# Expert rows of a mixture-of-experts stage: two loads of 64 partitions become one of 128

## Chip, cores and metric

One core of a Trainium2 chip. The metric is device microseconds of one execution. "TensorE" does matmuls, "ScalarE" and "VectorE" elementwise work, "GpSimd" small work and indirect transfers; "SyncE" (SP) only issues transfers here. Transfers are carried out by 16 DMA engines that all queues share.

## What is computed

A decoder trunk of two layers over 512 tokens of width 1024, in float32. Layer 0 mixes tokens with an RWKV-7 recurrence and a causal pooling, layer 1 with differential attention. After each of them stands a mixture of experts: the router picks one of 4 groups and then 2 of its 8 experts for each token, and the result is added to the residual. Cut to the part that matters:

```python
def expert_block(args):
    xb, e = args
    return (jax.nn.silu(xb @ w_gate[e]) * (xb @ w_up[e])) @ w_down[e]
# w_gate, w_up: 32 experts x 1024 x 512; w_down: 32 x 512 x 1024
y = yp[dest] * wt_s[:, None]
out = jnp.zeros((n_tok, D)).at[tok_s].add(y)
```

## The kernel before

**Rows of experts.** For each layer l, GpSimd scatters the normed token rows into a table xp in device memory ("expert_rows", line 148), 64 slots (TB, line 46) to each of 32 experts, with indirect transfers (line 2275). Experts with more than 64 tokens spill into extra blocks of 64 behind the main 2048 slots; a loop on each engine works them off at the end (lines 1122, 1690, 2108 and 2284; its row load is line 2286, to rows[0]). The sizes are fixed: 32 main blocks always run.

**One expert.** The function experts(l) stands once for each engine and is written as steps, one per expert e, with par = e % 2 naming the double buffers. The 64 rows (256 KB) are loaded into rows[par], a tile of 64 partitions x 1024 (line 499; both buffers lie on partitions 0 to 63, one behind the other along the free dimension). TensorE transposes them in 8 pieces (block_transposes, lines 1002 to 1007), ScalarE copies the result to xT[par] (block_copy, line 2030). TensorE multiplies with gate (line 1013) and up (line 1014), the two halves of one bank; ScalarE and VectorE form the hidden block (lines 2027, 1611, 1614), which lies on partitions 64 to 127; TensorE transposes it (lines 1019, 1021), ScalarE copies it, TensorE multiplies with down (line 1027). ScalarE and VectorE split the output into a rounded part and a rest (lines 2036, 1617), and TensorE spreads it to the tokens with one-hot matrices (combined, line 1035), from where VectorE adds it to x_sb with the expert's weight (line 1626).

**Weights.** 6 MB for each expert, in six transfers of 1 MB on SP's queue (load_half, line 605), into six slots of 2 MB, three for each parity. A half matrix is asked for as soon as TensorE has finished with that half of the slot's last user, so two experts' weights are on the way or in place. gate_up waits for the first halves, does four of eight pieces, waits for the second halves (line 1057) and does the rest.

**Order of the work.** TensorE's step e is: gate_up(e); combine(e-2) for two tiles; transposed(e+1); down(e-1); the hidden transposes of e; combine(e-2) for the other tiles (lines 1089 to 1100). ScalarE's step e is:

```python
tanh(e, par)
if not last:
    xround(e + 1, 1 - par)
if rows_left:
    load_rows(e + 3, 1 - par)
if not first:
    eround(e - 1, 1 - par)
hround(e, par)
```

xround waits for TensorE's transposes of e+1 (semaphore block_transposed) and copies them; the row load issued right behind it (line 2066, on ScalarE's queue) overwrites the buffer that these transposes have read. transposed(e) on TensorE waits for the load on the semaphore of its buffer, rows_loaded0 or 1. The loads of experts 0 and 1 are issued once all rows are dispatched, that of expert 2 after xround(0), and the rest from the steps.

Of the kernel before, what the change touches and what calls it, by code (L numbers as in the profile page):

```python
# [29 lines left out]
D = 1024  # L30
# [15 lines left out]
TB = 64  # L46
# [99 lines left out]
def build(nc, a, consts, ropes, out):  # L146
    at, _ = constant_table()
    xp = nc.dram_tensor("expert_rows", [SLOTS, D], F32, kind="Internal").ap()
    ctx = ExitStack()
    with ctx:  # L150
# [3 lines left out]
        def sem(name):  # L154
            return ctx.enter_context(nc.semaphore(name))
# [4 lines left out]
        def twice(name, n):  # L160

            with nc.sbuf_tensor(name + "_r", [P, n], F32R) as r:
                pass
            return sb(name, [P, n]), r
# [4 lines left out]
        S2, S2r = twice("scratch", 9 * SLAB)  # L169
# [14 lines left out]
        def bank(i):  # L184
            return bank_pair[i // 2][:, i % 2, :]

        def K(name, rows=P):
            return cst[0:rows, at[name][0]:at[name][1]]

        ident = K("ident")  # L190
# [133 lines left out]
        s_slot = sem("slots_made")  # L324
        s_disp = sem("rows_dispatched")

        s_rows = [sem(f"rows_loaded{i}") for i in range(2)]
        s_xt = sem("block_transposed")
        s_xr = sem("block_copied")
        s_up = sem("gate_up_mm")  # L330
# [23 lines left out]
        def wait_extra(eng, l, what, b, i=0):  # L354

            name, per, at_ = EXTRA_MARKS[what]
            eng.wait_ge(s_ov[l][name], b * per + at_ + i)
# [138 lines left out]


        o = 2 * UNIT
        rows = [S2[0:TB, o + D * i:o + D * i + D] for i in range(2)]
        o += 2 * D  # L500
        x_at = o
        o += 4 * NC * TB
# [36 lines left out]
        o = 2 * UNIT  # L539
# [25 lines left out]
        GU, HTB, YB, XTB = bank(0), bank(1), bank(2), bank(3)  # L565
# [135 lines left out]
        def _(pe):  # L701
# [100 lines left out]
            for j in range(NPAIR):  # L802
                ins = pe.matmul(bank(0)[0:H, :], K("head_sel")[:, H * j:H * j + H], rk_tmp[:, j, :], start=(j == 0), stop=(j == 3))
# [18 lines left out]
            for g in range(16):  # L822
# [3 lines left out]
                for j in range(NPAIR):  # L826
                    ins = pe.transpose(bank(g % 8)[:, P * j:P * j + P], arr[:, j, P * q:P * q + P], ident)
# [140 lines left out]
            for j in range(NPAIR):  # L968
                pe.wait_ge(s_gna, j + 1)
                ins = pe.matmul(bank(0)[0:H, :], K("head_sel")[:, H * j:H * j + H], yc_sq[:, T * j:T * j + T], start=(j == 0), stop=(j == 3))  # L970
# [30 lines left out]

            def block_transposes(par):
                cut = rows[par].rearrange("p (q c) -> p c q", c=NC)
                pe.matmul(XTB[:, 0:TB], cut[:, 0, :], ident[0:TB, 0:TB], start=True, stop=True)
                for c in range(1, NC):
                    ins = pe.transpose(XTB[:, TB * c:TB * c + TB], cut[:, c, :], ident[0:TB, 0:TB])  # L1006
                return ins

            def mm_in(o_, par, gate_w, up_w, lo=0, hi=NC):
# [28 lines left out]
            def experts(l):  # L1038
                B = EXPERTS * l

                def transposed(e, par, n):

                    pe.wait_ge(s_rows[par], 16 * (16 * l + n + 1))
                    if not (isinstance(e, int) and e == 0):
                        pe.wait_ge(s_xr, B + e)
                    block_transposes(par).then_inc(s_xt, 1)
# [42 lines left out]
                def step(e, par, n, behind=2, last=False):  # L1089

                    gate_up(e, par, n)
                    if behind == 2:
                        combine(e - 2, par, (0, 1))
                    if not last:
                        transposed(e + 1, 1 - par, n + 1 if par == 1 else n)
                    if behind >= 1:
                        down(e - 1, 1 - par, n if par == 1 else n - 1)
                    hidden_turned(e, par)
                    if behind == 2:
                        combine(e - 2, par, (2, 3))  # L1100

                pe.wait_ge(s_dg, l + 1)
                for half in range(2):
                    ins = pe.matmul(bank67[:, half, :], K("ones"), slot_diag[:, 512 * half:512 * half + 512], start=True, stop=True)
# [15 lines left out]
                n = pe.value_load(extra_tab[0:1, 0:1], min_val=0, max_val=EXTRA)  # L1120
# [140 lines left out]
            for half in range(2):  # L1261
                ins = pe.matmul(bank67[:, half, :], K("ones", 1), fn_row[:, 512 * half:512 * half + 512], start=True, stop=True)
# [548 lines left out]
        def _(act):  # L1811
# [213 lines left out]
            def tanh_half(par):  # L2025

                return act.activation(th[par], GU[0:TB, :], ACT.Tanh, scale=0.5)  # L2027

            def block_copy(par):
                return act.activation(xT[par], XTB.rearrange("p (c t) -> p c t", c=NC), ACT.Copy)  # L2030

            def hidden_copy(par):
                return act.activation(hT[par], HTB[:, 0:4 * TB].rearrange("p (c t) -> p c t", c=4), ACT.Copy)  # L2033

            def expert_rounded(par):
                return act.activation(eR[par], YB, ACT.Copy)  # L2036

            def experts(l):
                B = EXPERTS * l
                act.wait_ge(s_rt, 2 * l + 1)  # L2040
                gd = S2[:, rt0 + 16 + 128 + 4:rt0 + 16 + 128 + 4 + 16]
                act.activation(gd, gd, ACT.Exp).then_inc(s_re, 1)
                act.wait_ge(s_rt, 2 * l + 2)
                e2 = S2[:, e2_at:e2_at + 4]
                act.activation(e2, e2, ACT.Exp).then_inc(s_re, 1)

                def xround(e, par):
                    act.wait_ge(s_xt, B + e + 1)
                    if not (isinstance(e, int) and e <= 1):
                        act.wait_ge(s_up, B + e - 1)  # L2050
                    block_copy(par).then_inc(s_xr, 1)

                def hround(e, par):
                    act.wait_ge(s_ht, B + e + 1)
                    if not (isinstance(e, int) and e <= 1):
                        act.wait_ge(s_down, B + e - 1)
                    hidden_copy(par).then_inc(s_hr, 1)

                def tanh(e, par):
                    act.wait_ge(s_up, B + e + 1)  # L2060
                    if not (isinstance(e, int) and e <= 1):
                        act.wait_ge(s_h1, B + e - 1)
                    tanh_half(par).then_inc(s_th, 1)

                def load_rows(e, par):
                    act.dma_start(rows[par], xp[bass.ds(TB * e, TB), :]).then_inc(s_rows[par], 16)

                def eround(e, par):
                    act.wait_ge(s_down, B + e + 1)
                    if not (isinstance(e, int) and e <= 1):  # L2070
                        act.wait_ge(s_cm, 4 * (B + e - 1))
                    expert_rounded(par).then_inc(s_er, 1)

                act.wait_ge(s_disp, 16 * 2 * NT * (l + 1))
                load_rows(0, 0)
                load_rows(1, 1)

                act.wait_ge(s_sb, l + 1)
                act.activation(slot_row, bank67.rearrange("p a b -> p (a b)"), ACT.Copy).then_inc(s_sfb, 1)

                def step(e, par, first=False, last=False, rows_left=True):

                    tanh(e, par)
                    if not last:
                        xround(e + 1, 1 - par)
                    if rows_left:
                        load_rows(e + 3, 1 - par)
                    if not first:
                        eround(e - 1, 1 - par)
                    hround(e, par)  # L2090

                xround(0, 0)
                load_rows(2, 0)
                step(0, 0, first=True)
                step(1, 1)
                step(2, 0)
                with act.Fori(1, EXPERTS // 2 - 2) as i:
                    step(2 * i + 1, 1)
                    step(2 * i + 2, 0)
                step(EXPERTS - 3, 1, rows_left=False)  # L2100
                step(EXPERTS - 2, 0, rows_left=False)
                step(EXPERTS - 1, 1, last=True, rows_left=False)
                eround(EXPERTS - 1, 1)
                v = s_ov[l]

                act.wait_ge(s_down, B + EXPERTS)
                n = act.value_load(extra_tab[0:1, 0:1], min_val=0, max_val=EXTRA)
                with act.If(n > 0):
                    with act.Fori(0, n) as b:
                        wait_extra(act, l, "xt", b)  # L2110
                        block_copy(0).then_inc(v["act"], 1)
                        wait_extra(act, l, "up", b)
                        tanh_half(0).then_inc(v["act"], 1)
                        wait_extra(act, l, "ht", b)
                        hidden_copy(0).then_inc(v["act"], 1)
                        wait_extra(act, l, "down", b)
                        act.wait_ge(s_cm, 4 * (B + EXPERTS))
                        expert_rounded(0).then_inc(v["act"], 1)
                        wait_extra(act, l, "er", b)
                if l == 0:  # L2120
                    router_weights(1)
# [218 lines left out]
```

## Time and profile before

| | us |
|---|---|
| median of 3 runs (lowest, highest) | 1864.18 (1861.59, 1865.84) |
| profiled execution | 1855.11 |
| its span, first to last instruction | 1853.3 |
| TensorE busy in the span | 1616.4 (87%) |
| VectorE, ScalarE, GpSimd busy | 895.1, 404.1, 167.2 |
| mean granted TensorE clock | 0.945 of full speed |
| moved by the DMA engines | 486.24 MB, mean 262 GB/s |

The expert stage of layer 0 lies at about 416 to 930 us of the span, that of layer 1 at 1290 to 1836. The profile gives, for each engine and source line, busy time and what ended the waits before it; the chain that ended last is followed back from the last instruction to what released it, step by step. A piece "DMA x<-y" in that chain is time from the issue of a transfer to its landing, in which an engine waited for it. Matmul times overlap, as they are pipelined.

### The profile page before, as it was taken

How to read it: one execution, taken by the hardware profiler on the slowest of the kernel's cores; microseconds unless marked ns; L12 is line 12 of the kernel's file. 1: busy time of each engine (PE TensorE's matmuls, PEld its weight loads, DVE VectorE, ACT ScalarE, POOL GpSimd, SP SyncE). 2: the span in 40 equal slices, each digit the busy share in tenths (PEclk: the TensorE clock that was granted, in tenths of full speed). 3: DMA queues.
4: the chain of work that ended last, by engine and by line, in shares of the span. 5: the costliest groups of instructions: out<-in, count | busy, mean ns of one | idle time of the engine just before them, and what ended most of it. 6: DMA issues, size and time to landing. Idle time of an engine off the chain costs nothing.

```text
span 1853.3 us, 28446 instructions
## 1 busy us (share of the span) xinstructions
PE 1616.4 (87%) x10904; PEld 913.7 (49%) x10904; DVE 895.1 (48%) x1238; ACT 404.1 (22%) x837; POOL 167.2 (9%) x184
## 2 busy tenths in 40 slices
PE   6997878948999899999969997893999889888896
PEld 5675876724444433344447764581444344433442
DVE  3365353452555454554553446534355455444554
ACT  4642112211111111111132235521111111111111
POOL 3463221320000000000010001102000000000000
PEclk9998889979999999999989999896999999999997
DMA  7711000548999999999932230017999999999993
GB/s 258 263 46 58 4 3 17 229 157 300 391 396 395 401 401 398 398 397 399 418 102 72 91 136 1 1 52 280 343 395 395 394 395 395 403 397 394 392 380 146
DMA packets 95256, 486.24 MB, mean 262 GB/s; under 512 B 20269, under 2 KB 21805, under 8 KB 44142
## 3 DMA queue, kind: packets, MB, share of 16 engines
q1 hardware_dynamic: 82222, 452.07, 62.3%
q10 hardware_dynamic: 10144, 18.16, 3.5%
q0 software_dynamic: 2816, 14.94, 2.0%
q8 instruction: 55, 0.90, 0.2%
q14 instruction: 19, 0.16, 0.0%
HBM read 462.34 MB, written 22.81 MB: 262 GB/s over the span
## 4 chain that ended last, share of the span: by engine, by line
PE 48%; DMA 35%; DVE 7%; issue 3%; ACT 2%; POOL 2%; SPq 2%; DVEq 0%; POOLq 0%; ACTq 0%; PEldq 0%
DMA second_slot<-in_moe_w_up 34%; PE bank_pair L750 15%; PE bank_pair L1013 12%; PE bank_pair L1027 4%; PE bank_pair L732 4%; PE bank_pair L1035 3%; SPq L672 1%; DVE stat L1755 1%; PE bank_pair L1226 1%; POOL expert_rows L2275 1%; PE bank_pair L1006 1%; PE bank_pair L1215 1%; PE bank_pair L1019 1%; PE bank_pair L1246 1%; DVE x_sb L1626 1%
## 5 line engine op out<-in xcount | busy, mean ns | idle before, releaser
L1626 DVE SCALAR_TENSOR_TENSOR x_sb<-bank_pair,scratch,x_sb 128x1024 f32<-128x1024 f32 x260 | 321.7, 1279 | 17.7 <-PE bank_pair L1035 15.0
L1013 PE MATMUL bank_pair<-shared_scratch,scratch 128*64 128x512 f32 x528 | 243.5, 608 | 33.6 <-DMA shared_scratch<-in_moe_w_up 31.3
L1013 PE MATMUL bank_pair<-first_slot,scratch 128*64 128x512 f32 x512 | 231.7, 598 | 33.5 <-DMA second_slot<-in_moe_w_up 33.5
L1014 PE MATMUL bank_pair<-shared_scratch,scratch 128*64 128x512 f32 x528 | 243.5, 608 | 0.0
L1611 DVE SCALAR_TENSOR_TENSOR small_scratch<-small_scratch,bank_pair 64x512 f32<-64x512 f32 x65 | 44.3, 681 | 412.2 <-ACT small_scratch L2027 412.2
L1014 PE MATMUL bank_pair<-second_slot,scratch 128*64 128x512 f32 x512 | 231.7, 598 | 0.0
L1035 PE MATMUL bank_pair<-scratch_r 64*128 64x512 f32 x1040 | 191.3, 424 | 9.1 <-DVE x_sb L1626 7.7
L2027 ACT ACTIVATE small_scratch<-bank_pair 64x512 f32<-64x512 f32 x65 | 38.5, 593 | 571.7 <-PE bank_pair L1014 571.7
L1013 PEld LDWEIGHTS bank_pair<-shared_scratch,scratch 128*64 128x64 f32 x528 | 69.1, 139 | 186.6 <-issue 135.0
L1035 PEld LDWEIGHTS bank_pair<-scratch_r 64*128 64x128 f32 x1040 | 115.8, 191 | 78.4 <-issue 51.8
L1013 PEld LDWEIGHTS bank_pair<-first_slot,scratch 128*64 128x64 f32 x512 | 65.5, 136 | 179.9 <-issue 125.2
L1027 PE MATMUL bank_pair<-shared_scratch,small_scratch 128*64 128x512 f32 x528 | 122.3, 605 | 0.5 <-ACT small_scratch L2033 0.5
L1027 PE MATMUL bank_pair<-third_slot,small_scratch 128*64 128x512 f32 x512 | 116.9, 598 | 0.0
L1617 DVE TENSOR_TENSOR scratch_r<-bank_pair,scratch_r 128x512 fp32r<-128x512 f32 x65 | 44.9, 691 | 126.3 <-ACT scratch_r L2036 126.3
L750 PE MATMUL bank_pair<-scratch_r,second_slot_r 128*128 128x512 f32 x288 | 95.7, 410 | 3.2 <-DVE scratch L1335 2.9
L750 PE MATMUL bank_pair<-scratch_r,third_slot_r 128*128 128x512 f32 x256 | 87.0, 411 | 0.8 <-PE bank_pair L750 0.6
L2036 ACT ACTIVATE scratch_r<-bank_pair 128x512 fp32r<-128x512 f32 x65 | 38.9, 598 | 204.2 <-PE bank_pair L1027 204.2
L750 PE MATMUL bank_pair<-third_slot_r,scratch_r 128*128 128x512 f32 x256 | 81.0, 398 | 0.9 <-PE bank_pair L750 0.9
L2223 POOL TENSOR_TENSOR second_slot_r<-first_slot,second_slot_r 128x512 fp32r<-128x512 f32 x48 | 66.3, 1389 | 108.3 <-ACT second_slot_r L1838 107.7
L1014 PEld LDWEIGHTS bank_pair<-shared_scratch,scratch 128*64 128x64 f32 x528 | 69.1, 139 | 0.0
L750 PEld LDWEIGHTS bank_pair<-scratch_r,second_slot_r 128*128 128x128 f32 x288 | 57.4, 199 | 21.5 <-issue 4.5
L1006 PEld LDWEIGHTS bank_pair<-cst,scratch 64*128 64x128 f32 x455 | 65.9, 223 | 0.0
(320 smaller groups left out, 2383.2 us busy)
## 6 DMA issues: line engine op xcount, KB each, us to landing
shared_scratch<-in_moe_w_gate SPq DMA_DIRECT2D x64, 1024.0 KB, 25.2
shared_scratch<-in_moe_w_up SPq DMA_DIRECT2D x64, 1024.0 KB, 27.3
shared_scratch<-in_moe_w_down SPq DMA_DIRECT2D x64, 1024.0 KB, 27.6
third_slot<-in_moe_w_down SPq DMA_DIRECT2D x64, 1024.0 KB, 27.5
first_slot<-in_moe_w_gate SPq DMA_DIRECT2D x64, 1024.0 KB, 25.2
second_slot<-in_moe_w_up SPq DMA_DIRECT2D x64, 1024.0 KB, 27.2
scratch<-expert_rows ACTq DMA_DIRECT2D x64, 256.0 KB, 7.3
first_slot<-in_a_w_in SPq DMA_DIRECT2D x16, 512.0 KB, 9.0
```

What stands on the lines that cost most here:

```text
L732: ins = pe.matmul(out_of(h, s), l_of(h, s), r_of(h, s), start=True, stop=True)
L750: ins = pe.matmul(o_, l_, r_, start=(first and k == 0), stop=(last and k == 2))
L1006: ins = pe.transpose(XTB[:, TB * c:TB * c + TB], cut[:, c, :], ident[0:TB, 0:TB])
L1013: pe.matmul(o_[0:TB, :], xT[par][:, c, :], gate_w[:, c, :], start=(c == 0), stop=(c == NC - 1))
L1014: ins = pe.matmul(o_[TB:2 * TB, :], xT[par][:, c, :], up_w[:, c, :], start=(c == 0), stop=(c == NC - 1))
L1027: ins = pe.matmul(YB[TB * half:TB * half + TB, :], hT[par][:, c, :], w[:, c, 512 * half:512 * half + 512], start=(c == 0), stop=(c == 3))
L1035: ins = pe.matmul(bank_pair[2 + i % 2][:, half, :], chosen[par][r, P * i:P * i + P], (eR, eL)[rest][par][r, :], start=(rest == 0), stop=(r ...
L1611: return dve.scalar_tensor_tensor(out=h1[par], in0=th[par], scalar=1.0, in1=GU[0:TB, :], op0=ALU.add, op1=ALU.mult)
L1617: return dve.tensor_tensor(eL[par], YB, eR[par], ALU.subtract)
L1626: return dve.scalar_tensor_tensor(out=x_sb[:, i, :], in0=bank_pair[2 + i % 2].rearrange("p a b -> p (a b)"), scalar=expert_wts[:, i, bass. ...
L2036: return act.activation(eR[par], YB, ACT.Copy)
L2223: pool.tensor_tensor(aL[g % 4][:, 0:w], a_weights(g), aR[g % 4][:, 0:w], ALU.subtract).then_inc(s_clp, 1)
```

## The change

It puts the two row buffers into one tile of 128 partitions x 1024, rows[0] on partitions 0 to 63 and rows[1] on 64 to 127, at the place of the first buffer (the second's place stays unused). Expert blocks 2n and 2n+1 are neighbours in xp, so one transfer of 512 KB loads both. It is issued in every even step e for experts e+2 and e+3; before, step e loaded expert e+3. Expert 2's load, once issued before step 0, is part of step 0's. Both experts of a pair wait on one semaphore for the same count. The transposes of odd experts take the identity from partitions 64 to 127, to lie on the same partitions as the rows.

```diff
-        s_rows = [sem(f"rows_loaded{i}") for i in range(2)]
+        s_rows = sem("rows_loaded")
...
-        rows = [S2[0:TB, o + D * i:o + D * i + D] for i in range(2)]
+        two_rows = S2[:, o:o + D]
+        rows = [two_rows[TB * i:TB * i + TB, :] for i in range(2)]
         o += 2 * D
...
             def block_transposes(par):
                 cut = rows[par].rearrange("p (q c) -> p c q", c=NC)
-                pe.matmul(XTB[:, 0:TB], cut[:, 0, :], ident[0:TB, 0:TB], start=True, stop=True)
+                eye = ident[TB * par:TB * par + TB, TB * par:TB * par + TB]
+                pe.matmul(XTB[:, 0:TB], cut[:, 0, :], eye, start=True, stop=True)
                 for c in range(1, NC):
-                    ins = pe.transpose(XTB[:, TB * c:TB * c + TB], cut[:, c, :], ident[0:TB, 0:TB])
+                    ins = pe.transpose(XTB[:, TB * c:TB * c + TB], cut[:, c, :], eye)
...
-                    pe.wait_ge(s_rows[par], 16 * (16 * l + n + 1))
+                    pe.wait_ge(s_rows, 16 * (16 * l + n + 1))
...
-                def load_rows(e, par):
-                    act.dma_start(rows[par], xp[bass.ds(TB * e, TB), :]).then_inc(s_rows[par], 16)
+                def load_rows(e):
+                    act.dma_start(two_rows, xp[bass.ds(TB * e, 2 * TB), :]).then_inc(s_rows, 16)
...
-                load_rows(0, 0)
-                load_rows(1, 1)
+                load_rows(0)
...
-                    if rows_left:
-                        load_rows(e + 3, 1 - par)
+                    if rows_left and par == 0:
+                        load_rows(e + 2)
...
                 xround(0, 0)
-                load_rows(2, 0)
                 step(0, 0, first=True)
```

## Rows read from the trace of the kernel before

**Rows 1.** The page's chain that ended last: by engine, by line.
```profile
PE 48%; DMA 35%; DVE 7%; issue 3%; ACT 2%; POOL 2%; SPq 2%; DVEq 0%; POOLq 0%; ACTq 0%; PEldq 0%
DMA second_slot<-in_moe_w_up 34%; PE bank_pair L750 15%; PE bank_pair L1013 12%; PE bank_pair L1027 4%; PE bank_pair L732 4%; PE bank_pair L1035 3%; SPq L672 1%; DVE stat L1755 1%; PE bank_pair L1226 1%; POOL expert_rows L2275 1%; PE bank_pair L1006 1%; PE bank_pair L1215 1%; PE bank_pair L1019 1%; PE bank_pair L1246 1%; DVE x_sb L1626 1%
```

**Rows 2.** Windows: busy us by engine, then granted clock, DMA share, GB/s.
```profile
540.00:880.00 340.00, 310.14 (x1626) 138.35 (x1624) 168.97 (x187) 45.68 (x84) 0.00 (x0) 1.00 1.01 398
...
1420.00:1760.00 340.00, 306.62 (x1601) 135.76 (x1597) 168.75 (x187) 44.46 (x82) 0.00 (x0) 1.00 1.01 396
```

**Rows 3.** Chain in order of time, layer 0: start, us, what.
```profile
506.30 0.57 PE bank_pair L1013
...
521.02 0.57 PE bank_pair L1013
...
528.64 26.57 DMA second_slot<-in_moe_w_up
555.25 0.64 PE bank_pair L1013
559.51 28.74 DMA second_slot<-in_moe_w_up
...
884.18 0.64 PE bank_pair L1013
```

**Rows 4.** The same chain, layer 1.
```profile
1402.51 26.70 DMA second_slot<-in_moe_w_up
1429.26 0.64 PE bank_pair L1013
...
1760.06 0.64 PE bank_pair L1013
```

**Rows 5.** DMA issues from 438 to 443 us: number, KB each, us to landing.
```profile
second_slot<-in_moe_w_up SPq DMA_DIRECT2D x2, 1024.0 KB, 11.2
```

**Rows 6.** DMA from 890 to 905 us, GB/s in 40 slices and packets.
```profile
GB/s 437 371 524 393 393 415 371 524 393 393 415 393 524 371 393 415 459 459 393 393 393 481 437 393 393 415 502 415 371 437 371 503 415 393 415 371 546 371 393 415
DMA packets 868, 6.32 MB, mean 422 GB/s; under 512 B 96, under 2 KB 96, under 8 KB 96
```

**Rows 7.** The same from 548.3 to 564.7 us, one expert.
```profile
GB/s 460 330 380 260 310 180 310 330 320 340 460 420 380 460 440 380 460 400 420 440 420 420 440 400 440 440 380 460 400 420 420 440 400 440 400 440 420 380 460 420
DMA packets 940, 6.52 MB, mean 398 GB/s; under 512 B 112, under 2 KB 112, under 8 KB 176
```

**Rows 8.** The same from 417 to 421 us and from 1849 to 1853 us.
```profile
GB/s 0 0 0 0 0 0 0 41 328 287 369 205 164 164 246 164 492 205 328 123 451 205 287 328 164 164 205 41 123 164 0 0 0 0 0 0 0 0 0 0
DMA packets 160, 0.52 MB, mean 131 GB/s; under 512 B 32, under 2 KB 32, under 8 KB 160
...
GB/s 410 369 451 451 369 328 410 451 369 410 410 492 369 369 410 451 369 369 369 573 369 287 410 492 410 369 369 492 369 451 328 492 410 369 82 0 0 0 0 0
DMA packets 387, 1.39 MB, mean 347 GB/s; under 512 B 48, under 2 KB 48, under 8 KB 387
```

**Rows 9.** Timeline of one step: start, us, engine, line.
```profile
609.36 0.47 PE L1004 MATMUL bank_pair<-cst,scratch 64*128 64x64 f32 x2
...
610.77 0.49 ACTq L2066 DMA_DIRECT2D scratch<-expert_rows  x1
...
626.01 0.47 PE L1004 MATMUL bank_pair<-cst,scratch 64*128 64x64 f32 x2
```

**Rows 10.** The row load's line (min/median/max), and an up matrix's landing.
```profile
L2066 ACTq DMA_DIRECT2D scratch<-expert_rows x64: 472/481/615, 416.5 to 1749.4; - x64
...
DMA to landing us min/median/max: 3.3/7.3/9.1
...
second_slot<-in_moe_w_up SPq DMA_DIRECT2D x64, 1024.0 KB, 27.2
```

**Rows 11.** Timeline of step 1: row transposes and hidden transposes.
```profile
441.47 0.69 PE L1004 MATMUL bank_pair<-cst,scratch 64*128 64x64 f32 x2
...
446.42 0.68 PE L1019 MATMUL bank_pair<-cst,scratch 64*128 64x64 f32 x2
```

## Prediction

> **What bounds the kernel now.** I began with the chain of waits on the page, because a busy share alone cannot say who decides the end. TensorE has 48% of the chain and one weight transfer, second_slot from in_moe_w_up, 34% [rows 1]. So the two mixture-of-experts stages alternate between TensorE and the DMA engines, and the next question is when each of them decides. In the windows over the long middle of each stage the DMA share is full (1.01, which is all 16 engines) while TensorE, at a granted clock of 1.00 (2.4 GHz), is busy 310 of 340 us: the DMA engines are the bound there, and they deliver 398 and 396 GB/s [rows 2].
>
> The chain in order of time gives the two paces. Early in the layer it runs through TensorE alone and one expert takes 521.02 - 506.30 = 14.72 us. Later it consists of waits for the second half of an up matrix; for layer 0 they end at 555.25 (expert 9) and, ten such pieces on, at 884.18 (expert 29): 328.93 / 20 = 16.45 us per expert [rows 3]. Layer 1 has the same picture from 1429.26 to 1760.06: 16.54 us [rows 4]. So TensorE would be 1.7 us per expert faster than the weights arrive. That the DMA queue never runs dry on the way shows in the landing time of the up matrix: 11.2 us after issue at 440 us [rows 5], 26.6 us in the chain at 528.64 [rows 3]; there is always work queued, so every microsecond of DMA time saved is passed on.
>
> What do 16.45 us of DMA time consist of? Six weight loads of 1 MB are 6.291 MB. In a window near the end of the layer, where no rows are loaded any more, the rate is 422 GB/s, and 6.291 / 0.422 = 14.91 us [rows 6]. In a window of one expert with its row load the mean is 398 GB/s, and the reader should look at the row of slices: the second to the tenth slice, of 0.41 us each, lie at 180 to 380 GB/s and the others around 420 [rows 7]. The dip is the row load. It costs 16.45 - 14.91 = 1.54 us of DMA time in layer 0 and 16.54 - 14.91 = 1.63 us in layer 1, though its 0.262 MB at 422 GB/s would take 0.62 us. Why? Where the rows of experts 0 and 1 are loaded with nothing else on the DMA engines, 0.52 MB take the slices from 0.7 to 3.0 us of a 4 us window: some 226 GB/s, in packets of 4 KB. The stores of the output, also packets of 4 KB but from 128 partitions, move 1.39 MB in 3.5 us: 397 GB/s [rows 8]. So it is not the packet size. The load to 64 partitions alone runs at half rate, and beside weights it slows the weights too.
>
> This has the form of a limit on the side of the on-chip memory. The Trainium skill, "SBUF — State Buffer", section "Door 1: The DMA port swizzle", says that partitions 0 to 63 reach only 8 of the 16 ports and so half the bandwidth, and that only one transfer over all 128 partitions reaches all; the 226 against 397 GB/s agree with it.
>
> **The change, part by part.** (a) Row loads. Before, 32 loads of 64 partitions per layer; after, 16 of 128 partitions with the same bytes. Their price afterwards is not in the trace for a load beside weights. Its lower bound is the bytes at 422 GB/s, 0.62 us per expert; the upper bound is that nothing changes, 1.54 and 1.63 us. I take the nearest row of the same packet size and partitions, the stores: 0.262 / 0.397 = 0.66 us. Count: in both layers the loads of experts 3 to 31 lie in the stretch where the DMA engines are full, 29 of them. Expert 2's rows used to be loaded before it and now come with expert 3's, so 30 experts' rows are paid afterwards. Layer 0: 29 x 1.54 = 44.7 before, 30 x 0.66 = 19.8 after: 24.9 us saved. Layer 1: 29 x 1.63 = 47.3, less 19.8: 27.5 us saved. Sum 52.4 us.
>
> By the skill's port rate (the same section: 27.2 GB/s for each port, 218 for eight) a row load costs 1.20 us on eight ports and 0.60 on sixteen; as an estimate that gives 2 x (29 x 1.20 - 30 x 0.60) = 34 us. I stay with the rows, since they show 1.54 to 1.63 for the load beside weights.
>
> (b) Does TensorE let the gain through? Expert 7's gate and up end at 528.64; the middle of expert 29's would come 22 steps later less half a pair of matrices (559.51 - 555.25 = 4.26): 528.64 + 323.8 - 4.3 = 848.2 [rows 3]. The DMA path would be at 884.18 - 24.9 = 859.3, still later by 11. In layer 1: 1402.51 + 323.8 - 4.3 = 1722.0 against 1760.06 - 27.5 = 1732.6 [rows 4]. The pace becomes 14.91 + 0.66 = 15.57 us, 0.85 above TensorE's, so DMA decides only from about expert 16 on. If TensorE bounded everything, the two layers would give 36 + 38 = 74 us; that is the cap.
>
> (c) The time a load has. Even experts' rows used to be asked for two steps ahead, now one. The load is issued at 610.77, after the copy of expert e+1's transposes, and TensorE starts the next transposes at 626.01 [rows 9]: 15.2 us, and some 14.3 at the new pace. Landing takes 7.3 us in the median, 9.1 at most, for 256 KB [rows 10]. Twice the bytes at the same transfer rate would add about the length of the dip again, 4 us; 11 to 13 us fit. In the first two steps the time is shorter, some 9 us, and TensorE may wait 2 us or so there; the 11 us in (b) hide it, and if this cover were gone it would cost 4 us over both layers.
>
> (d) ScalarE's queue. 32 issues of 0.48 us become 16 per layer [rows 10]. ScalarE waits for TensorE in every step, so I cost this at nothing. Behind the issue in that queue stands the rounding of expert e-1's output, which waits for the down matmuls anyway. SP and GpSimd are passed by nothing; the load of extra rows in layer 1 is unchanged.
>
> (e) TensorE. Odd experts' transposes read partitions 64 to 127, as the transposes of the hidden layer always do. Two of those take 0.68 us, two of the row transposes 0.69 us [rows 11]: same price. The Trainium skill, "TensorE: Matmul & The Clock Gate", section "Part 3: Packing small matmuls — row/col tiling", says that a weight load overlaps running matmuls only if its row group differs. That speaks against the change: the matmul before these transposes works on rows 64 to 127. By it one weight load of 0.3 us per odd expert would be laid bare, as an estimate 5 us per layer on TensorE. In the sum both give zero, since the 11 us in (b) hide it.
>
> (f) One semaphore for both buffers counts 16 per pair; it adds no wait. The layer's first load is now 512 KB: at the rates of [rows 8] the first two loads already took 2.3 us together, and 0.52 MB at 397 take 1.3, so at worst nothing and at best under 1 us. Nil.
>
> **Sum.** The profiled execution took 1855.11 us (span 1853.3): 1855.1 - 52.4 = 1802.7. The median of the runs is 9.1 us above that execution; I carry this over: 1864.2 - 52.4 = 1811.8, say 1812.
>
> **Rivals.** *Half a gain.* Only what the idle comparison shows goes away: 0.262 / 0.226 - 0.66 = 0.50 us per expert; the rest of the dip comes from two queues mixing on the same engines and stays. A row load then costs 1.04 and 1.13 us: 2 x 13.4 = 27 us saved, 1837. For it: idle runs cannot show mixing. Against: the dip lowers the sum of both queues.
>
> *Nothing.* The dip comes from the source, a block of 256 KB read from neighbouring addresses by all engines, and doubles with the block: 29 x 1.54 becomes 30 x 1.54 and the time is 1864 to 1867. The half rate of idle row loads can be read so too; a load's source is not in the stores. The same number would come if the change did not do what it says, the pair not being spread over both halves.
>
> *Late rows (slower).* TensorE waits at the even experts' transposes. At TensorE's own pace such a load has 14.72 - 1.41 = 13.3 us, as it is issued 1.41 after the transposes before it (610.77 - 609.36 [rows 9]); each microsecond of landing above that lengthens the pair. Some 13.5 pairs lie before the middle of expert 29, so its time becomes 848.2 + 13.5 x (landing - 13.3), which passes today's 884.2 when landing passes 16.0 us. At twice the largest landing seen, 18.2 us, it is 914.4, 30 us late, and in layer 1 1788.2, 28 us late: 1864 + 58 = 1922. Landing like the weights, 27 us [rows 10], would cost far more. For it: half the former lead. Against: a row load moves within some 3 us once it has started.
>
> **How the numbers follow.** Forecast 0.76, half a gain 0.14, nothing 0.06, late rows 0.04. The likeliest case alone goes from 1802 to 1822: bytes at 422 GB/s give 1809.5, the runs scatter by 4 us, and a price of 0.8 us gives 1820. With half a gain the range is 1802 to 1838. About 0.2% (3.7 us) is what a measurement of this kernel can tell from no change. Faster 0.90, same 0.06, slower 0.04.
>
> **What would show it.** In the changed profile: about 420 GB/s in nearly all slices of a pair of experts, mean of the middle windows near 420; 15.5 to 15.6 us per expert in the chain, with TensorE's 14.7 reaching up to expert 16 or so; 32 row loads landing in 8 to 13 us; no TensorE wait for them but in the first steps. A dip of doubled length every second expert would prove me wrong in (a); waits of the transposes on the row load, in (c).

## The result

The changed kernel takes 1800.67 us (median of 4 runs, 1792.80 to 1805.77) against 1862.88 us (4 runs, 1852.28 to 1865.84) of the kernel before: a ratio of 0.9672, 95% interval 0.962 to 0.9725. I had forecast 1812 and a range of 1802 to 1838; the median lies 1.3 us below it, and the move is 62.2 us where the sum said 52.4. A second comparison on one chip (first experiment below) gives 0.9704, interval 0.9677 to 0.9731, which is 55.0 of 1857.3 us; its two medians are 57.9 us apart. In the changed stages the traces show the mechanism of the prediction, with some sizes a little off. What failed is the time from which the sum started, and the scatter allowed for it.

### The profile page after: what moved, and what is told of

The parts are those of the page before. It is cut to its first block, busy times and chain, and to the rows that moved or that the text cites. A ratio compares the mean times of both kernels' runs of the same rounds, so it can differ in the third digit from the quotient of the medians.

```text
span 1791.2 us, 28375 instructions
## 1 busy us (share of the span) xinstructions
PE 1602.3 (89%) x10904; PEld 908.9 (51%) x10904; DVE 895.5 (50%) x1238; ACT 404.1 (23%) x837; POOL 166.2 (9%) x184
## 3 DMA queue, kind: packets, MB, share of 16 engines
q1 hardware_dynamic: 82222, 452.07, 62.1%
## 4 chain that ended last, share of the span: by engine, by line
PE 62%; DMA 20%; DVE 9%; ACT 2%; issue 2%; POOL 2%; SPq 2%; DVEq 0%; POOLq 0%; ACTq 0%; PEldq 0%
PE bank_pair L1015 18%; DMA second_slot<-in_moe_w_up 18%; PE bank_pair L751 15%; PE bank_pair L1029 8%; PE bank_pair L1037 5%; PE bank_pair L733 3%; PE bank_pair L1008 2%; PE bank_pair L1021 1%; SPq L673 1%; PE bank_pair L1228 1%; DVE stat L1757 1%; DMA scratch<-expert_rows 1%; POOL expert_rows L2275 1%; PE bank_pair L1248 1%; PE bank_pair L1006 1%
## 5 line engine op out<-in xcount | busy, mean ns | idle before, releaser
L1016 PEld LDWEIGHTS bank_pair<-second_slot,scratch 128*64 128x64 f32 x512 | 66.2, 137 | 0.0
## 6 DMA issues: line engine op xcount, KB each, us to landing
first_slot<-in_a_w_in SPq DMA_DIRECT2D x16, 512.0 KB, 10.2
```

What stands on the lines that cost most here:

```text
L1016: ins = pe.matmul(o_[TB:2 * TB, :], xT[par][:, c, :], up_w[:, c, :], start=(c == 0), stop=(c == NC - 1))
```

## The profile after

The page's chain by line. The weight transfer, which had 34% [rows 1], is down to 18%, and TensorE's lines have taken its place.

```profile
PE 62%; DMA 20%; DVE 9%; ACT 2%; issue 2%; POOL 2%; SPq 2%; DVEq 0%; POOLq 0%; ACTq 0%; PEldq 0%
```

Windows over the middle of both expert stages (busy us by engine, then granted clock, DMA share, GB/s). The DMA engines are as full as in [rows 2], but they now move 421 GB/s in place of 398 and 396.

```profile
540.00:860.00 320.00, 312.47 (x1644) 140.43 (x1642) 172.15 (x191) 45.60 (x84) 0.00 (x0) 1.00 1.01 421
1400.00:1700.00 300.00, 292.47 (x1539) 131.24 (x1539) 162.52 (x179) 42.84 (x79) 0.00 (x0) 1.00 1.01 421
```

The DMA engines over one pair of experts (700 to 731.1 us), one row load of 512 KB among them: GB/s in 40 slices, then packets, then the queue of the row loads. The dip of [rows 7] is gone; no slice is under 395.

```profile
GB/s 400 432 421 432 411 432 411 432 411 432 411 432 411 432 411 432 411 432 421 411 416 432 395 416 427 443 411 432 411 432 411 432 411 432 400 443 421 421 411 421
DMA packets 1870, 13.09 MB, mean 421 GB/s; under 512 B 208, under 2 KB 208, under 8 KB 336
...
q10 hardware_dynamic: 144, 0.52, 4.2%
```

The chain in order of time, layer 0, then the last wait for weights of layer 1 (start, us, what). Line 1015 is the gate product, 1037 the spreading to the tokens.

```profile
420.46 9.00 DMA scratch<-expert_rows
...
633.86 1.14 PE bank_pair L1037 x7
...
648.59 1.14 PE bank_pair L1037 x7
...
663.91 26.79 DMA second_slot<-in_moe_w_up
690.74 0.64 PE bank_pair L1015
695.00 26.81 DMA second_slot<-in_moe_w_up
...
819.44 26.79 DMA second_slot<-in_moe_w_up
846.26 0.64 PE bank_pair L1015
...
1699.41 0.64 PE bank_pair L1015
```

Three things are to be read here. TensorE alone still needs 648.59 - 633.86 = 14.73 us per expert, as in [rows 3], though half of its row transposes now work on partitions 64 to 127. The waits for weights begin only at 690.74, 286.3 us after the layer's first row load, with expert 19, where they began at 555.25 with expert 9; from there the pace is (846.26 - 690.74) / 10 = 15.55 us in place of 16.45. And there is one wait for rows, in step 1: the load issued at 420.46 was 9.00 us under way.

The row load's own line (issue time min/median/max) and its landing. It takes 0.34 us to issue in place of 0.48 [rows 10] and lands in 7.9 us, barely later than half of it did (7.3).

```profile
L2068 ACTq DMA_DIRECT2D scratch<-expert_rows x32: 334/339/369, 404.5 to 1689.3; - x32
...
DMA to landing us min/median/max: 3.2/7.9/9.1
```

**Where 62.1 us of span went.** I cut both profiles at four points that each chain has: the issue of a layer's first row load, the first square sum behind layer 0's experts, and the last final row (1847.59 and 1785.42).

| stretch | before | after | difference |
|---|---|---|---|
| start to first row load of layer 0 | 416.5 | 404.5 | -12.0 |
| expert stage of layer 0 | 523.9 | 498.2 | -25.7 |
| between the stages | 350.0 | 355.0 | +5.0 |
| expert stage of layer 1 and final norm | 557.2 | 527.7 | -29.4 |

The points in the chain, before and then after (start, us, what):

```profile
416.46 3.46 DMA scratch<-expert_rows
...
940.40 1.16 ACT scratch L1850 x2
...
1290.43 3.29 DMA scratch<-expert_rows
...
1847.59 2.38 DVE scratch L1722 x2
```

```profile
404.47 3.25 DMA scratch<-expert_rows
...
902.71 1.16 ACT scratch L1852 x2
...
1257.70 3.28 DMA scratch<-expert_rows
...
1785.42 2.38 DVE scratch L1724 x2
```

The expert stages account for 55.1 us. The first and the third row are not touched by the change. In the first the granted clock differs: windows of the kernel before,

```profile
150.00:250.00 100.00, 78.56 (x2072) 68.32 (x2074) 49.79 (x77) 20.32 (x36) 21.44 (x18) 0.81 0.04 13
```

and of the kernel after. The column behind the five engines is the clock: 0.81 against 0.91 of 2.4 GHz, a mean over times at full and at half clock, in a stretch in which TensorE is idle for a fifth of the time.

```profile
150.00:250.00 100.00, 76.75 (x2399) 71.25 (x2400) 52.15 (x81) 18.01 (x32) 23.26 (x19) 0.91 0.04 14
```

The change does not set this clock. Over the twelve profiles of this study the same window shows 0.90 or 0.91 in five, whose first row load stands at 403.9 to 407.7 us, and 0.81 to 0.83 in seven, where it stands at 409.6 to 416.5 us. Both groups hold kernels that load one expert at a time and kernels that load pairs; here is the source experiment below, whose loads are those of before up to their source address and whose first one stands at 403.9:

```profile
150.00:250.00 100.00, 76.83 (x2408) 71.37 (x2406) 52.34 (x82) 17.65 (x31) 22.95 (x19) 0.91 0.04 14
```

## The experiments

Pace is taken from the chain's waits for weights late in layer 0. Two theories run through all: **ports** (a transfer to partitions that reach only half of the memory's ports runs at half rate and holds up the weights), and against it that the number or size of transfers, the source, or the number of partitions makes the gain.

**Once more, five rounds on one chip.** The kernel is the changed one.

> The changed kernel once more, beside the kernel before on the same chip in five rounds. Why: the first measurement gave 62.2 us less (1862.9 to 1800.7), 10 more than the sum of the prediction. In the two profiles only 55.1 us lie in the two expert stages (layer 0: 523.9 to 498.2, layer 1: 557.2 to 527.7); 12.0 lie in the first 416 us, which the change does not touch, and where the granted clock differs (0.80 against 0.90 in one stretch of 50 us), and 5.0 were lost again between the stages. Theory A (ports; the rest is scatter of the clock in stages that the change does not touch): 52 to 57 us less, ratio 0.969 to 0.972, and in its profile the expert stages take 498 and 528 us again while the first 400 us take anything from 400 to 417. Theory B (the change also shortens what lies outside the stages, for instance by the clock that it leaves behind): 60 us or more, ratio 0.968 or less, and the first stage short again.

Measured: 1799.35 us against 1857.27 (medians), 57.9 us less; the ratio of 0.9704 (0.9677 to 0.9731) makes it 55.0. Its profile has 498.1 and 529.4 us in the two expert stages, 53.6 less than the first profile of before together, and its first row load at 407.3. The ratio and the stages speak for theory A, a change worth some 55 us; the medians alone would lie between the two theories. The first stretch is scatter. Four experiments with the order of loads of before lie at 403.9, 409.6, 411.5 and 413.5, the two profiles of the changed kernel at 404.5 and 407.3. The profile of before was simply the slowest of the twelve at this point.

**The pair on 64 partitions.** Half the transfers, as in the change, but to partitions 0 to 63:

```diff
-        two_rows = S2[:, o:o + D]
-        rows = [two_rows[TB * i:TB * i + TB, :] for i in range(2)]
+        two_rows = S2[0:TB, o:o + 2 * D].rearrange("p (k d) -> p k d", k=2)
+        rows = [S2[0:TB, o + D * i:o + D * i + D] for i in range(2)]
...
-                eye = ident[TB * par:TB * par + TB, TB * par:TB * par + TB]
+                eye = ident[0:TB, 0:TB]
...
-                    act.dma_start(two_rows, xp[bass.ds(TB * e, 2 * TB), :]).then_inc(s_rows, 16)
+                    act.dma_start(two_rows, xp[bass.ds(TB * e, 2 * TB), :].rearrange("(k p) d -> p k d", k=2)).then_inc(s_rows, 16)
```

> The changed kernel, but the pair's 512 KB go to partitions 0 to 63, experts side by side along the free dimension; half the number of loads, the same lead, the same packets of 4 KB. Theory A (ports): the dip stays and is twice as long, some 3.1 us of DMA time per pair, pace 16.4 to 16.6 us per expert late in the stage, and the time is that of the kernel before within 0.3%. Rival C (fewer, larger transfers, or the source of 512 KB instead of 256 KB, bring the gain): pace 15.6, time 3% below before. A late load may add a little: landing could reach 11 us.

Measured: 1865.81 us, ratio 1.005 (1.0031 to 1.0069). Landings of the chain's weight waits run from 582.60 to 881.08 over 18 experts: 16.58 us. The slices of 0.8 us over a pair show one dip of twice the length, and the load lands in 10.2 us at the median:

```profile
GB/s 417 457 367 447 457 367 447 457 348 467 402 293 278 263 303 278 248 308 457 358 457 437 377 457 407 407 457 397 407 457 377 437 457 367 447 457 367 447 457 348
```

Fewer and larger transfers alone bring nothing. The kernel is even 0.5% slower, more than the 0.3% that I had allowed. The trace shows rows that come late in step 1 (a wait of 2.6 us for TensorE's products and of 3.4 for its weight loads in layer 0; a landing of 11.3 us stands in each layer's chain) and less even gaps between the weights; no run prices these apart.

**64 partitions, but 32 to 95.** The kernel before with its 64 loads; only the destination moves, for all but the first two loads of each layer:

```diff
+        mid_rows = [S2[32:96, o + D * i:o + D * i + D] for i in range(2)]
...
-                    act.dma_start(rows[par], xp[bass.ds(TB * e, TB), :]).then_inc(s_rows[par], 16)
+                    act.dma_start(mid_rows[par], xp[bass.ds(TB * e, TB), :]).then_inc(s_rows[par], 16)
...
-                load_rows(0, 0)
-                load_rows(1, 1)
+                first_rows(0, 0)
+                first_rows(1, 1)
```

TensorE still reads partitions 0 to 63, half of which then hold old rows, so the values are not the experts'; the number of products is the same, and layer 1 has its extra block (its row load stands at 1745.9 us).

> The kernel before with its own order, one load of 64 rows per expert, two buffers; only the loads from expert 2 on go to partitions 32 to 95 in place of 0 to 63. The transposes still read partitions 0 to 63, so from expert 2 on the upper half of what they read is what experts 0 and 1 left there, and the number of extra blocks in layer 1 may differ; the work is otherwise the same. Theory A in the form of the port rule (partitions 0 to 63 share 8 ports, 64 to 127 the other 8; 32 to 63 and 64 to 95 reach all 16 with 64 partitions): the dip goes, pace 15.5 to 15.6, up to expert 29 of layer 0 about 25 us less than before. Rival D (it is the number of partitions, 64 against 128, that halves the rate): dip and pace 16.45 as before.

Measured: 1802.28 us, ratio 0.9717 (0.9684 to 0.9749), pace (852.85 - 728.42) / 8 = 15.55 us, and two row loads of 256 KB leave no trace in the slices of a pair:

```profile
GB/s 391 444 391 465 381 444 402 444 402 407 423 439 423 412 433 423 423 412 433 412 433 402 444 402 444 402 444 402 433 412 402 444 433 412 433 412 433 402 444 412
```

This is the sharpest of the tests: source, size, packets, number of partitions and place in the order of work are those of before, and the whole gain is there. Nor do the dips come from idle DMA engines: their busy share is 1.01 with dips [rows 2] and without them, so they are as busy and move less. The Trainium skill, "SBUF — State Buffer", section "Door 1: The DMA port swizzle", has partitions 0 to 63 on eight ports and 64 to 127 on the other eight, each port taking four partitions of one block of 32 and four of the next; by it 32 to 95 reach all sixteen. The run agrees. It does not agree with what the prediction took from the same page, that only one transfer over all 128 partitions reaches every port: here 64 partitions suffice. What the runs show is that the destination decides; that its ports are the reason rests on that page.

**One expert on 128 partitions.** The kernel before, 256 KB per load:

```diff
+        wide_rows = [S2[:, o + D * i:o + D * i + D // 2] for i in range(2)]
...
+                    act.dma_start(wide_rows[par], xp[bass.ds(TB * e, TB), :].rearrange("p (h f) -> (p h) f", h=2)).then_inc(s_rows[par], 16)
...
-                load_rows(0, 0)
-                load_rows(1, 1)
+                first_rows(0, 0)
+                first_rows(1, 1)
```

> The kernel before with its own order and lead; from expert 2 on the 256 KB of one expert go to 128 partitions of 2 KB each. The transposes read partitions 0 to 63 as before, half of it old rows, so the values are not the experts' and the extra blocks of layer 1 may differ in number; the work is otherwise the same. Theory A: no dip, 0.65 to 0.75 us per load (more packets, of 2 KB), pace 15.6, time 2.8 to 3% below before: the whole gain without pairs. Rival C (size of the transfer or its source): pace 16.4, time as before.

Measured: pace (855.94 - 731.17) / 8 = 15.60 us, so a load costs 15.60 - 14.91 = 0.69 us, 0.05 more than in packets of 4 KB. The time, 1772.83 us, cannot be set beside the others: the expert rows being others, layer 1 has no extra block, which takes some 25 us in the trace of before (1812 to 1836 us). Pairs are not what brings the gain: 25 us more would give some 1798.

**Two loads on two halves, one per expert.** Even experts on partitions 0 to 63, odd ones on 64 to 127, each loaded in its own step:

```diff
-        rows = [S2[0:TB, o + D * i:o + D * i + D] for i in range(2)]
+        rows = [S2[TB * i:TB * i + TB, o:o + D] for i in range(2)]
...
-                pe.matmul(XTB[:, 0:TB], cut[:, 0, :], ident[0:TB, 0:TB], start=True, stop=True)
+                eye = ident[TB * par:TB * par + TB, TB * par:TB * par + TB]
+                pe.matmul(XTB[:, 0:TB], cut[:, 0, :], eye, start=True, stop=True)
...
-                    ins = pe.transpose(XTB[:, TB * c:TB * c + TB], cut[:, c, :], ident[0:TB, 0:TB])
+                    ins = pe.transpose(XTB[:, TB * c:TB * c + TB], cut[:, c, :], eye)
```

> The kernel before with one load of 64 rows per expert, but odd experts' rows on partitions 64 to 127, even ones' on 0 to 63, at one place of the free dimension. Over a pair all ports carry the same bytes, but never in one transfer. Theory A: each load still goes through 8 ports and dips as before, pace 16.4 to 16.5, time within 0.3% of before. Rival E (only the sum of bytes per port over a pair counts, since weights are queued deep): pace 15.6, time 3% below before. The transposes of odd experts on the upper half, which this kernel has too, should cost nothing visible while TensorE decides: 14.7 us per expert early in the stage.

Measured: 1856.95 us, ratio 1.001 (0.9981 to 1.0038), 16.52 us per expert. Both dips of a pair are there, the one on the upper half as deep as the other:

```profile
GB/s 444 402 444 402 444 402 433 412 444 322 296 280 307 391 455 391 455 391 444 391 455 391 455 402 444 391 455 391 444 402 423 275 264 296 381 391 444 402 444 402
```

**Both loads at once.** The changed kernel, its pair loaded by two transfers one behind the other:

```diff
-                    pe.wait_ge(s_rows, 16 * (16 * l + n + 1))
+                    pe.wait_ge(s_rows, 32 * (16 * l + n + 1))
...
-                    act.dma_start(two_rows, xp[bass.ds(TB * e, 2 * TB), :]).then_inc(s_rows, 16)
+                    act.dma_start(rows[0], xp[bass.ds(TB * e, TB), :]).then_inc(s_rows, 16)
+                    act.dma_start(rows[1], xp[bass.ds(TB * e + TB, TB), :]).then_inc(s_rows, 16)
```

> The changed kernel with its layout and schedule, but the pair is loaded by two transfers issued one behind the other, rows of the even expert to partitions 0 to 63 and rows of the odd one to 64 to 127. So the same bytes go to all 128 partitions at about the same time, but no single transfer spans them. Theory A1 (both loads are spread over all 16 engines, one drains before the other; each goes through 8 ports): dips of some 3 us per pair as with one expert per load, pace 16.4 to 16.6, time of the kernel before within 0.4%. Rival (what counts is that both halves are asked for within a microsecond, since the packets of two transfers mix): pace 15.6 to 15.9, time 2 to 3% below before.

Measured: 1860.89 us, ratio 1.0018 (0.9991 to 1.0045), 16.51 us per expert, one dip of six or seven slices of 0.8 us:

```profile
GB/s 447 397 427 447 397 427 427 417 417 417 407 447 417 397 457 417 397 447 407 298 253 263 278 263 278 283 387 437 427 407 427 407 437 427 407 437 417 407 437 417
```

It is not enough that all partitions are written within a few microseconds; one transfer has to span the ports. Both loads went through ScalarE's queue here; two loads from two queues were not run.

**The source.** Rows 8 KB apart in the table, same 64 partitions:

```diff
-                    act.dma_start(rows[par], xp[bass.ds(TB * e, TB), :]).then_inc(s_rows[par], 16)
+                    act.dma_start(rows[par], xp[bass.ds(TB * e, 2 * TB), :].rearrange("(p k) d -> p k d", k=2)[:, 0, :]).then_inc(s_rows[par], 16)
```

> The kernel before, but each load reads every second row of 128 in the table (8 KB apart, over 512 KB) and writes the same 64 partitions; so the rows belong to two experts, the values are not the experts', and the extra blocks of layer 1 may differ in number. Theory A (the destination decides): dips and 16.45 us per expert as before. Rival F (the dip comes from reading one closed block of 256 KB): shorter dips, pace under 16.2.

Measured: pace (873.07 - 542.94) / 20 = 16.51 us and the dips of before; its time of 1824.71 us (one run) lacks the extra block. How the rows lie in the table does not matter.

```profile
GB/s 402 323 268 288 318 437 397 427 437 397 437 437 397 437 437 397 437 427 407 437 417 392 268 253 288 348 417 447 407 417 447 397 427 427 407 437 427 387 457 427
```

**The load issued later.** First by some 5 us, at the end of the step:

```diff
-                    if rows_left and par == 0:
-                        load_rows(e + 2)
                     if not first:
                         eround(e - 1, 1 - par)
                     hround(e, par)
+                    if rows_left and par == 0:
+                        load_rows(e + 2)
```

> The changed kernel with the pair's load issued at the end of the even step (after the copy of the hidden transposes) in place of after the row copy: some 4.4 us later. Of the 13.3 us that TensorE's own pace leaves, about 9 stay, and landing takes 7.9 at the median. Theory: no wait but in step 1 of each layer, where TensorE waits up to 2 us, all of it hidden: time within 0.3% of the changed kernel. Rival: landing scatters enough to cost; 0.5% and more slower.

Measured: 1802.18 us, ratio 0.9715 (0.9665 to 0.9764) against 0.9704 of the changed kernel, pace 15.55. Apart from each layer's first load the only waits for rows are those of TensorE's weight loads in step 1, 2.6 us in layer 0 and 1.1 in layer 1. Then by a whole step:

```diff
                     tanh(e, par)
+                    if rows_left and par == 1:
+                        load_rows(e + 1)
                     if not last:
                         xround(e + 1, 1 - par)
-                    if rows_left and par == 0:
-                        load_rows(e + 2)
...
-                step(EXPERTS - 3, 1, rows_left=False)
+                step(EXPERTS - 3, 1)
```

> The changed kernel with the pair's load issued one step later, right behind the odd step's first activation, about when TensorE ends its gate and up products and some 1 us before it wants the rows. Theory: TensorE waits for landing (7.9 us) less 1 to 1.5 in every pair, so a pair takes 29.4 + 6.6 = 36 us in place of 31.1, TensorE decides throughout, and the DMA engines run empty. From expert 1 to 29 14 pairs give 92 us over TensorE's own pace, which is 11 below the DMA path: 80 us per layer more than the changed kernel, 160 in all, 1960. If the load lands sooner with idle engines (3.5 us when alone) the wait shrinks to 3 or 4 us per pair: 33 us per pair, 45 us per layer, 1890.

Measured: 2080.34 us, ratio 1.1206 (1.115 to 1.1262), 120 us above what I expected. The chain of one pair, and windows of the same stretch (the number behind the engines is the clock):

```profile
475.61 8.59 DMA scratch<-expert_rows
...
485.74 5.21 PE bank_pair L1029 x16
...
502.07 3.58 PE bank_pair L1029 x16
```

```profile
480.00:482.00 2.00, 0.00 (x0) 0.00 (x0) 0.00 (x0) 0.00 (x0) 0.00 (x0) 0.50 0.99 416
482.00:484.00 2.00, 0.00 (x0) 0.00 (x0) 0.00 (x0) 0.00 (x0) 0.00 (x0) 0.50 1.03 432
...
486.00:488.00 2.00, 2.00 (x6) 0.47 (x4) 0.00 (x0) 0.45 (x1) 0.00 (x0) 0.50 0.24 102
```

The wait is what the mechanism says, but I mis-sized two things. The load lands in 8.6 us and TensorE waits 7.8 of them (109.8 us in 14 waits of layer 0), not 6.6. And TensorE's clock, which falls to 0.50 (1.2 GHz) during the wait, is still there when it works again, so that the down products behind the wait take 5.21 us in place of 3.58. From 436.13 to 948.64 (13 pairs) a pair takes 39.4 us, not 36. Fifteen pairs at 39.4 - 29.4, less the 10 us by which TensorE was ahead, are 140 us per layer and fit the 281 us above the changed kernel.

**No row loads at all** (but the layer's first):

```diff
-                    pe.wait_ge(s_rows, 16 * (16 * l + n + 1))
+                    pe.wait_ge(s_rows, 16 * (l + 1))
...
-                    if rows_left and par == 0:
-                        load_rows(e + 2)
```

> The changed kernel with only the first row load of each layer; all experts work on the rows of experts 0 and 1, so the values are not the experts' and layer 1 may have no extra block (which alone took some 25 us off in two other kernels). It prices the row loads that are left and tests where TensorE takes over. From the first row load to the middle of expert 29 layer 0 takes 441.7 us in the changed kernel. By the DMA engines alone: 30 x 0.64 less, 422.5. By TensorE alone: 848.2 - 416.5 = 431.7 from the trace of before. Theory (the later one decides): 431 to 433, hardly a wait for weights, DMA share still full or just under it; 10 us less per layer. Rival (the two bounds do not overlap cleanly, weights still block now and then): 436 and more.

Measured: no wait for weights in layer 0; TensorE is busy in the whole window at 422 GB/s:

```profile
540.00:840.00 300.00, 300.00 (x1593) 137.17 (x1591) 166.79 (x184) 44.46 (x82) 0.00 (x0) 1.00 1.01 422
```

The middle of expert 29 comes 433.6 us after the first row load, against 441.8 in the changed kernel: 8 us, not 19, since TensorE takes over at 14.72 us per expert. It is just above the 431 to 433 expected. From step 1 on it is some 1.7 us behind the changed kernel, and the clock differs there: 18 to 20 us after the first row load, behind a pause of 0.9 us that both have, TensorE's granted clock is back at 0.50 in this run and stays at 1.00 in the changed kernel. The values are not the experts', but the extra block is there (its row load stands at 1726.1 us, 52 us before the end, as in the changed kernel). So its time of 1779.23 us can be set beside the 1799.35: 20 us less, where 10 per layer were expected. By the cut points of the table above layer 0 gives 8.5 us of it (489.8 in place of 498.2) and layer 1 with the final norm 10.2 (517.5 in place of 527.7). So what row loads still cost in the changed kernel is 8 to 10 us per layer, of the 19 us of DMA time they take.

## Right and wrong, by the prediction's steps

**What bounds the kernel, and the price of a row load: right.** 1.54 and 1.63 us of DMA time went to a load of 0.62 us worth of bytes because of its destination; the 32 to 95 and source experiments show this.

**(a): right.** Price afterwards 15.55 - 14.91 = 0.64 us, taken as 0.66. To the middle of expert 29 layer 0 saved 467.7 - 441.8 = 25.9 us (24.9 predicted) and layer 1 469.6 - 441.7 = 27.9 (27.5). The estimate of 34 us over both layers from the port rate of the Trainium skill, "SBUF — State Buffer", section "Door 1: The DMA port swizzle", was too low beside these 53.8: on eight ports it has 1.20 us for a load, and the trace 1.54 and 1.63. Why a load beside weights costs more than that stays open.

**(b): right in kind.** TensorE lets the gain through. The run without row loads, where TensorE alone decides, reaches the middle of expert 29 8 us sooner; I had said 11. DMA decides from expert 19, not 16.

**(c): right.** Rows land in 7.9 us, well inside the time. I expected 8 to 13: I had added the length of the dip for the second half, but it goes with the ports; 0.26 MB more cost 0.6 us. TensorE waits 1.1 us in step 1 of layer 0.

**(d), (e), (f): right as far as the runs show,** all at nothing. With the measured 0.64 us the sum in (a) gives 44.7 + 47.3 - 60 x 0.64 = 53.6 us, and the chains show 53.8, so nothing is left for them; (d) and (f) were not run apart. For (e), TensorE's pace is unchanged to 0.01 us, so the 5 us per layer that the rule on row groups of the Trainium skill ("TensorE: Matmul & The Clock Gate", section "Part 3: Packing small matmuls — row/col tiling") gave as an estimate do not show at 14.73 us per expert.

**The rivals.** Half a gain is ruled out by a window of 421 GB/s: two queues mix on the same engines at no cost, once both reach all ports. "Nothing" is ruled out by moving the source and the destination separately. The late rows exist as a mechanism, and at 8.6 us of landing and next to no lead they cost 281 us, but the change leaves 13 us of lead.

**The sum: a little low.** 52.4 against 55.0 on one chip by the ratio, and against 57.9 by the medians. The middles of expert 29 account for 1.4 us of that, and 1.2 of these are the load's price: 0.64 us in place of 0.66, sixty times.

**What failed: the start of the sum, "The median of the runs is 9.1 us above that execution; I carry this over", and "the runs scatter by 4 us".** I took 1864.2 us and the scatter from three runs (1861.59 to 1865.84). All three were slow ones. On the three chips of the experiments the kernel before has medians of 1852.5, 1856.7 and 1857.3 us, 7 to 12 us lower; of its 42 runs there only 9 are as slow as the fastest of my three, and on one chip 16 runs go from 1849.29 to 1866.37, a scatter of 17 us. The 9.1 us were no fixed distance either: the profiled executions of the changed kernel lie 7.9 and 1.8 us below their medians. From 1857.3 the same sum gives 1804.9, inside the range; the rest to the measured 1799.4 to 1800.7 is what the sum was low by.

A part of the scatter goes with the clock that TensorE is granted in the first 416 us, as the window rows above show. The page of before has the low values in its fourth to sixth slice (8 tenths), which I did not use. Over whole runs it is the same: of 13 runs of the kernel before on one chip one of 1848.87 us has a mean granted clock of 0.953, and the slowest, 1867.24 us, has 0.939; the correlation of time and clock (-1 would be a straight line) is -0.72, -0.91 and -0.92 on the three chips. Four runs on each side leave some 10 us of doubt in the difference: the measured 62 and the predicted 52 (a ratio of 0.972) both lie within the interval of 0.962 to 0.9725. So the 0.2% that I said a measurement can tell was too fine as well. The start should have been lower and the lower edge of the range some 10 us below it; the mechanism in the expert stages needed no change for that. That the time came out only 1.3 us below the range is no merit of the sum: another three runs of before would have moved the forecast by more. How much of the 62.2 us is scatter of before and how much of after, these runs cannot separate.

## What to carry to other kernels

A transfer that writes only partitions 0 to 63, or only 64 to 127, can cost far more than its bytes where the DMA engines are full (here 1.54 us in place of 0.62), since it holds up what runs beside it: look for dips in the GB/s slices at its landing times, and divide the lost rate by its count. Which partitions it writes matters more than how many or how large it is: 64 of them from 32 to 95 were as good as 128. One transfer has to span both halves; two do not add up. And where an early part of a kernel, in which TensorE is idle for a fifth of the time, runs at a varying clock, three runs are too few to start a forecast from. The range has to hold that scatter, which the times of several profiles at one fixed point show.

## What I had not expected of the hardware

- 64 partitions from 32 to 95 are as good as 128 (15.55 us per expert both). From 0 to 63 (16.45) or by turns from 0 to 63 and 64 to 127 (16.52) they are equally bad.
- A row load beside weights in flight lost 0.92 us to the half rate, more than the 0.50 that the idle comparison of [rows 8] shows; why is open.
- After a wait of 7.8 us TensorE goes on at half clock for a few microseconds (0.50 from 486 to 488 us), and a pair takes 10.0 us more than at TensorE's own pace.
